# The last unit pair of a stage multiplied by token halves, with the norms and the next pair in halves behind it

## Chip, cores and metric

The kernel runs on one core of one Trainium2 chip. The metric is the device time of one execution in microseconds. The trace comes from one profiled execution; TensorE (PE), Vector (DVE), ScalarE (ACT), Pool (POOL) and the DMA queue of SyncE (SP) are its engines.

## What is computed

Two layers of a diffusion trunk on 512 latent and 128 context tokens, model width 1024, feed-forward width 2816, all in fp32. Of the reference, what matters here:

```python
def trunk_layer(x, mod, g_mix_pre, g_mix_post, g_ffn_pre, g_ffn_post, w_ffn_in, w_ffn_conv, w_ffn_out, mixer):
    shift1, scale1, gate1, shift2, scale2, gate2 = mod
    h = rmsnorm(x, g_mix_pre) * (1 + scale1) + shift1
    y, ctx_state = mixer(h)
    x = x + gate1 * rmsnorm(y, g_mix_post)
    h = rmsnorm(x, g_ffn_pre) * (1 + scale2) + shift2
    x = x + gate2 * rmsnorm(conv_ffn(h, w_ffn_in, w_ffn_conv, w_ffn_out), g_ffn_post)
    return x, ctx_state
```

`mod` is silu(c) times a weight of 1024 by 6144 per layer, once with the conditioning of the latent tokens and once with that of the context tokens. Layer 0's mixer pools and attends over all tokens, layer 1's attends in windows and neighbourhoods.

## The kernel before

The residual `x`, the normed `h` and the sublayer's result `y` lie in SBUF feature-major: 128 partitions, eight chunks (1024 features), 640 tokens. An fp32 product is made of three products of rounded parts: high by high, high by low, low by high. A **unit** is 128 rows of a stage's output: for every chunk k six matmuls, three products for each half of 320 tokens. The first half goes to `bankA[s]`, the second to `bankB[s]`, with s = 0 or 1 for even and odd units. The stages of a layer are its input projection ("in"), the mixer's output projection ("mix", eight units), and, for two halves of the feed-forward width, "fin0", "fout0", "fin1", "fout1" (22 units of eight chunks and eight units of eleven chunks, by turns).

Weights come by SP's queue into `raw` (two slots). ScalarE makes the rounded high part `whi` (L560), Vector the low part `wlo` (L890). ScalarE and Vector also drain the banks (L597, L967; L1274 and L1275 where a unit is added to `y`) and work on what they drain. Vector makes the modulation as well, in layer 0: a row of chunks loaded by SP, each multiplied with the activated c by two instructions with a sum (`mod_chunk`, L904). They are spread over the units of the stages; SP loads the next chunk when an earlier one has been used (`s_mused`).

Each engine has its own instruction list written out by hand, with semaphores between them; within an engine the order is that of the list. Where a stage ends in a norm (layer 0 and 1, after mix and after fout1), these steps follow one another, each on all 640 tokens:

- ScalarE squares each unit's row of `y` (L604), Vector adds the squares of units 0 to 6 into `acc` (L1289). When all eight units are multiplied, TensorE sums `acc` and the eighth square over features with a matrix of ones (`stat_added` L1660, `stat` L1651). ScalarE takes the root (L610), Vector the reciprocal (L984), and TensorE spreads it over the partitions (L1671).
- Vector scales the rows of `y`, and Vector and Pool add them to `x` (`post_norm`: L990, L1032, L1024; Pool L1525 for chunks 1, 3, 5).
- ScalarE squares the rows of `x`, TensorE sums them, and root, reciprocal and spread follow again.
- Row by row in two buffers: Vector scales `x` (L990), ScalarE applies scale and shift (L631, latent and context tokens by two instructions), Pool casts to the high part of `h` (L1475), Vector subtracts for the low part (L1012). TensorE multiplies the first unit pair of the next stage row by row as they come (`first_pair`, `pair_chunk` L1727 and L1728). The stage's third unit has weights of its own (`third`, L1600 and L1601) and begins when the first pair is done.

At the end of the program the summed rows of `x` are stored by SP.

Of the kernel before, what the change touches and what calls it, by code (L numbers as in the profile page):

```python
# [31 lines left out]
P = 128  # L32
# [31 lines left out]
ADDED = ((0, "mix"), (0, "fout1"), (1, "mix"), (1, "fout1"))  # L64
THIRD = [UNITS[p][0] + 2 for p in ((0, "in"), (0, "mix"), (0, "fin0"), (1, "in"), (1, "mix"), (1, "fin0"))]
# [58 lines left out]
def program(nc, a, o):  # L124
    with ExitStack() as ctx:
# [44 lines left out]
        csilu = sb("csilu", [P, 2 * KD])  # L170
        cst = sb("cst", [P, KD, 4], F32R)
# [44 lines left out]
        assert pos[0] <= region_f + 2 * FH * NT * 4  # L216
        third_hi = at("third_hi", [P, KD * P], F32R, region_f + 4 * 3840)
# [21 lines left out]
        gated_home = {1: tn[1], 3: hf[1], 5: tn[1]}  # L239
# [32 lines left out]
        inverse_rows = psf[:, 2048:2048 + NT]  # L272
        key_inverse = [psf[:, 3072:3072 + NT], psf[:, 2048:2048 + NT]]
# [17 lines left out]
        s_cwsilu = sem("wide_c_activated")  # L291
# [14 lines left out]
        s_stat = sem("square_summed")  # L306
        s_std = sem("deviation_ready")
# [114 lines left out]


        @block.sync
        def _(sp):
# [5 lines left out]
            sp.dma_start(cvec[:, :], a["cvec"]).then_inc(s_cvec, 16)  # L431

# [10 lines left out]
            sp.dma_start(cwide0[:, :, :].rearrange("p a n -> p (a n)"), a["cwide"]).then_inc(s_cwide, 16)  # L443
# [28 lines left out]
            sp.dma_start(cwide1[:, :, :].rearrange("p a n -> p (a n)"), a["cwide"]).then_inc(s_cwide, 16)  # L472
# [24 lines left out]
            def half(pairs, n0, w0, m0, d0, ffl):  # L497
# [26 lines left out]
                for s in range(2):  # L524
                    wide(n + 8 + s, s, w8, w0 + 2 * pairs + s, 8)
                    sp.wait_ge(s_mused, 2 * s + m + 13)
                    for b in range(2):
                        chunk_in(2 * s + m + 13 + b, b, ring1)
# [3 lines left out]
            sp.wait_ge(s_mused, 53)  # L532
            chunk_in(53, 1, ring1)
            wide(53, 1, w8, 45, 8)
            half(9, 54, 46, 54, 8, 22)
# [11 lines left out]
            for k in range(KD):  # L547
                sp.wait_ge(s_tu, 56 + k + 3)
                sp.dma_start(o["x"][:, k * NT:(k + 1) * NT], x[:, k, :]).then_inc(s_outx, 16)
            sp.wait_ge(s_out, 16 * 4)  # L550
            sp.wait_ge(s_outx, 16 * KD)
# [3 lines left out]
        def _(act):  # L555
# [26 lines left out]
            def run(phase, evac, first=None):  # L582
# [5 lines left out]
                if knext == kk:  # L588
# [10 lines left out]
            def square(k, n, src, s, out=None):  # L599

                act.wait_ge(s_stat, k + (8 * n + 1))

                act.nop(nofuse=True)
                nc.scalar.activation(sq[s] if out is None else out, src, ACT.Square).then_inc(s_sq, 1)  # L604

            def deviation(n):
                act.wait_ge(s_stat, 8 * n + 10)
                if n:
                    act.wait_ge(s_row, n)
                nc.scalar.activation(std[:, 0:5], token_sums[:, :, 0], ACT.Sqrt, bias=EPS).then_inc(s_std, 1)  # L610

            def load_sqrt():

                nc.scalar.activation(std[:, 5:6], ident[:, 0:1], ACT.Sqrt, bias=EPS)

            def pre_norm(layer, which, begun=False):
# [3 lines left out]
                hidx = 8 * (2 * layer + which // 2)  # L620
                if not begun:
                    deviation(n)
                with act.Fori(0, KD // 2) as h:
                    for s in range(2):
                        act.wait_ge(s_t, 2 * h + (8 * n + s + 1))
                        act.wait_ge(s_hl, 2 * h + (hidx + s + 1))
# [10 lines left out]
            def post_norm(layer, which, squares):  # L637
                n = norm_index(layer, which)
                if layer == 0:
                    act.wait_ge(s_mused, 26 if which == 1 else 80)  # L640
                deviation(n)
                if squares:
                    with act.Fori(0, 4) as h:
                        for s in range(2):
                            act.wait_ge(s_tu, 2 * h + (8 * n + s + 3))
                            square(2 * h + s, n + 1, chunk(x, 2 * h + s), s)

            act.wait_ge(s_cvec, 16)
            nc.scalar.activation(csilu[:, :], cvec[:, :], ACT.Silu).then_inc(s_csilu, 1)
            act.wait_ge(s_csilu, 1)  # L650
            nc.scalar.activation(cst[:, :, 0:2], csilu[:, :].rearrange("p (k s) -> p k s", s=2),
                                 ACT.Copy).then_inc(s_cst, 1)
            for m in range(16):
# [12 lines left out]
                if m == 14:  # L666
                    deviation(0)
# [5 lines left out]
            pre_norm(0, 0, True)  # L673
            hi_third(2)

            def wide_silu(cwide, n):
                act.wait_ge(s_cwide, 16 * n)
                nc.scalar.activation(cwide[:, :, :], cwide[:, :, :], ACT.Silu).then_inc(s_cwsilu, 1)

            wide_silu(cwide0, 1)  # L680
            load_sqrt()


# [97 lines left out]
            def y_phase(phase, norm, copies, squares):  # L781
                u0, n = UNITS[phase]

                def f(h, s, u):
                    if copies:
                        copy_a(part(y, 2 * h + s, 0, HT), s)
                    if squares:
                        act.wait_ge(s_fa, u + 3)
                        act.wait_ge(s_fb, u + 3)
                        square(2 * h + s, norm, chunk(y, 2 * h + s), s)  # L790

                def first(h, s, u):
# [4 lines left out]
                    square(s, norm, chunk(y, s), s, acc if s == 0 else sq[s])  # L797
# [1280 lines left out]
```

## Time and profile before

| | us |
|---|---|
| median of 3 runs | 1690.62 |
| lowest, highest | 1690.41, 1691.84 |
| profiled execution, its own time | 1695.22 |
| its span, first to last instruction | 1693.4 |

| engine | busy us | share of the span |
|---|---|---|
| TensorE | 1592.8 | 94% |
| Vector | 1091.1 | 64% |
| ScalarE | 669.6 | 40% |
| Pool | 153.8 | 9% |

The mean granted clock of TensorE is 0.974 of full. The chain of work that ended last lies on TensorE for 83% of the span, on Vector for 6%, on ScalarE for 2%. All times in the rows below are of the one profiled execution, which took longer than the median of the runs; a start is counted from the first instruction. In the waits and timelines, `[4.46 <-DVE work L1289]` means that the engine was idle for 4.46 us before the instruction and what ended it.

### The profile page before, as it was taken

To read this page: it belongs to the slowest core of one execution; us is meant where nothing else is said; L and a number is where in the kernel's file an instruction comes from. 1 tells how busy PE (TensorE), PEld (TensorE's weight loads), DVE (VectorE), ACT (ScalarE), POOL (GpSimd) and SP (SyncE) were. 2 spreads that over 40 slices of the span, in tenths; PEclk is the share of its full clock that TensorE was granted. 3 is DMA by queue.
4 is the path that set the end of the run, shared out by engine and by line. 5 is a ranking of instruction groups with operands and counts; after the bars stand their busy time and mean duration, and the time that the engine had idled before them with its cause. 6 is when DMAs were issued, how large, how long until landed. Compare 5 with 4: busy or idle time off the path is not lost.

```text
span 1693.4 us, 31680 instructions
## 1 busy us (share of the span) xinstructions
PE 1592.8 (94%) x11837; PEld 1532.6 (91%) x11837; DVE 1091.1 (64%) x2060; ACT 669.6 (40%) x1138; POOL 153.8 (9%) x165
## 2 busy tenths in 40 slices
PE   7899999789999999999889989989899999999996
PEld 4898788789999999999889877789799999999995
DVE  5897777867777767778762248853766631566634
ACT  6523764254442134442241147643544421344410
POOL 1533000020000000000110213400200000000001
PEclk9999999999999999999999989999899999999998
DMA  9332003413334533345322110102022222222221
GB/s 361 97 124 82 26 2 140 158 38 112 111 121 160 191 109 112 112 132 205 126 94 74 50 60 8 45 26 75 14 86 75 82 72 69 75 74 74 81 69 62
DMA packets 43779, 160.41 MB, mean 95 GB/s; under 512 B 5184, under 2 KB 6208, under 8 KB 43440
## 3 DMA queue, kind: packets, MB, share of 16 engines
q1 hardware_dynamic: 40896, 152.00, 27.5%
q0 software_dynamic: 1584, 6.38, 1.1%
q8 instruction: 53, 0.87, 0.2%
q10 hardware_dynamic: 1216, 0.92, 0.2%
q14 instruction: 30, 0.25, 0.0%
HBM read 155.74 MB, written 3.54 MB: 94 GB/s over the span
## 4 chain that ended last, share of the span: by engine, by line
PE 83%; DVE 6%; issue 3%; ACT 2%; POOL 0%; ACTq 0%; POOLq 0%; DVEq 0%
PE ps L1587 29%; PE ps L1588 29%; PE ps L1787 4%; PE ps L1816 3%; PE ps L1635 3%; PE ps L1802 3%; PE ps L1651 2%; PE ps L1727 2%; PE ps L1728 1%; PE ps L1613 1%; PE ps L1614 1%; DVE ring L904 1%; DVE work L990 1%; PE ps L1600 1%; PE ps L1601 1%
## 5 line engine op out<-in xcount | busy, mean ns | idle before, releaser
L560 ACT ACTIVATE whi<-raw 128x1024 fp32r<-128x1024 f32 (+1 forms) x160 | 179.4, 1123 | 534.8 <-PE ps L1588 488.4
L1587 PE MATMUL ps<-hh,whi 128*128 128x320 f32 x880 | 272.0, 309 | 1.1 <-DVE wlo L890 1.1
L1588 PE MATMUL ps<-hl,whi 128*128 128x320 f32 x880 | 271.9, 309 | 0.0
L1587 PE MATMUL ps<-hh,wlo 128*128 128x320 f32 x880 | 271.9, 309 | 0.0
L1588 PE MATMUL ps<-hh,wlo 128*128 128x320 f32 x880 | 271.9, 309 | 0.0
L1588 PE MATMUL ps<-hh,whi 128*128 128x320 f32 x880 | 271.9, 309 | 0.0
L1587 PE MATMUL ps<-hl,whi 128*128 128x320 f32 x880 | 271.9, 309 | 0.0
L890 DVE TENSOR_TENSOR wlo<-raw,whi 128x1024 fp32r<-128x1024 f32 (+1 forms) x160 | 208.9, 1308 | 58.9 <-ACT whi L560 58.7
L1587 PEld LDWEIGHTS ps<-hh,whi 128*128 128x128 f32 x880 | 165.2, 188 | 1.4 <-DVE wlo L890 1.4
L1588 PEld LDWEIGHTS ps<-hh,whi 128*128 128x128 f32 x880 | 165.2, 188 | 0.0
L1588 PEld LDWEIGHTS ps<-hh,wlo 128*128 128x128 f32 x880 | 165.2, 188 | 0.0
L1588 PEld LDWEIGHTS ps<-hl,whi 128*128 128x128 f32 x880 | 165.2, 188 | 0.0
L1587 PEld LDWEIGHTS ps<-hl,whi 128*128 128x128 f32 x880 | 165.2, 188 | 0.0
L1587 PEld LDWEIGHTS ps<-hh,wlo 128*128 128x128 f32 x880 | 165.2, 188 | 0.0
L967 DVE COPY work<-ps 128x192 f32<-128x192 f32 (+1 forms) x180 | 49.6, 318 | 75.5 <-PE ps L1588 72.0
L815 ACT ACTIVATE work<-work,wconv 128x642 f32<-128x642 f32 x88 | 73.5, 836 | 54.8 <-DVE work L967 36.5
L1587 PE MATMUL ps<-ffh,whi 128*128 128x320 f32 x308 | 95.2, 309 | 0.0
L1588 PE MATMUL ps<-ffh,whi 128*128 128x320 f32 x308 | 95.2, 309 | 0.0
L1587 PE MATMUL ps<-ffl,whi 128*128 128x320 f32 x308 | 95.2, 309 | 0.0
L1588 PE MATMUL ps<-ffl,whi 128*128 128x320 f32 x308 | 95.2, 309 | 0.0
L1587 PE MATMUL ps<-ffh,wlo 128*128 128x320 f32 x308 | 95.2, 309 | 0.0
L1588 PE MATMUL ps<-ffh,wlo 128*128 128x320 f32 x308 | 95.2, 309 | 0.0
(262 smaller groups left out, 3336.9 us busy)
## 6 DMA issues: line engine op xcount, KB each, us to landing
raw<-in_w SPq DMA_DIRECT2D x134, 512.0 KB, 3.6
work<-in_wmodt SPq DMA_DIRECT2D x54, 512.0 KB, 3.7
raw<-in_w SPq DMA_DIRECT2D x32, 704.0 KB, 4.2
ring<-in_wmodt SPq DMA_DIRECT2D x26, 512.0 KB, 3.8
work<-in_wmod SPq DMA_DIRECT2D x16, 512.0 KB, 6.1
work<-in_rpb POOLq DMA_DIRECT2D x8, 448.0 KB, 4.4
x<-in_x SPq DMA_DIRECT2D x8, 320.0 KB, 6.6
out_x<-x SPq DMA_DIRECT2D x8, 320.0 KB, 2.2
```

Source lines behind the costliest of these rows:

```text
L560: nc.scalar.activation(whi[:, s, 0:kk * P], raw[:, s, 0:kk * P], ACT.Copy).then_inc(s_hi, 1)
L815: nc.scalar.activation(cb[s], ub[s][:, 1:1 + CW], ACT.Copy, scale=wconv[:, bass.ds(2 * h + (2 * f0 + s), 1), 1]).then_inc(s_c1, 1)
L890: V.tensor_tensor(wlo[:, s, 0:kk * P], raw[:, s, 0:kk * P], whi[:, s, 0:kk * P].bitcast(F32), ALU.subtract).then_inc(s_lo, 1)
L967: last = V.tensor_copy(dst, bankB[s][:, f:f + n])
L1587: T.matmul(bankA[s], slot(w, s, k), h[:, k, 0:HT], start=st, stop=sp_)
L1588: last = T.matmul(bankB[s], slot(w, s, k), h[:, k, HT:NT], start=st, stop=sp_)
L1635: last = T.matmul(out, h[:, k, t * P:(t + 1) * P], w[:, :, k * P:(k + 1) * P], start=k == 0 and n == 0, stop=k == KD - 1 and n == 2)
L1651: ins = T.matmul(token_sums[:, t, :], sq[s][:, t * P:(t + 1) * P], onesd[:, :], start=first and t in (0, 4), stop=last and t in (3, 4))
L1727: T.matmul(bankA[s], slot(w, s, k), h[:, k, 0:HT], start=st, stop=sp_)
L1787: ins = T.matmul(scores_of(job, c, c + w), q[job.rows, job.q0:job.q0 + P], k[job.rows, k0:k0 + w], start=n == 0, stop=n == 2)
L1802: T.transpose(turned_probs[half][:, c:c + P], pb[j % 4][:, c:c + P], ident[:, :])
L1816: T.matmul(values_bank[job.rows, 0:P], v[:, t, job.v_col:job.v_col + DH], pts[:, job.half, c:c + P], start=i == 0, stop=i == len(keys) - 1)
```

## The change

The last two units of the stages that end in a norm leave the loop. Their products come in the order unit 6 first half, unit 7 first half, unit 6 second half, unit 7 second half. TensorE's sums of squares are made for each half, in between: those of `acc` (units 0 to 5 now) after the first half of unit 6, those of the last two units for the first half in the midst of unit 6's second half. The spread of the first half's reciprocal stands between the two second halves. Scaling, sums into `x` (Vector and Pool), squares of `x` and the rows of the next "fin0" are instructions on 320 tokens, first all eight rows of the first half, then of the second. The start of layer 1 keeps whole rows. Part of the modulation's chunks move: the two of the mix's seventh unit in layer 0 go to fin0's first pairs, two of fout1's to the end of fout0. The activation of c, which ScalarE made twice on a copy spread over all partitions, is made once on a small array, stored to DRAM, and loaded spread. `x` is stored by halves.

The core of the diff:

```diff
 # TensorE
+            def sum_tiles(g, rows, first, last):
+                for i, c in enumerate(TILES):
+                    ins = T.matmul(half_sums[g][:, i, :], rows[:, HT * g + c:HT * g + c + P], onesd[:, :],
+                                   start=first and i == 0, stop=last and i == 2)
+                return ins
...
+            def x_sums(b, g):
+                pe.wait_ge(s_std, 4 * b + g + 2)
+                for k in range(KD):
+                    pe.wait_ge(s_xsq, 16 * b + 8 * g + k + 1)
+                    sum_tiles(g, sq[k % 2], k == 0, k == KD - 1).then_inc(s_xst, 1)
+            def last_pair(phase, b, kk, hi, lo):
...
+                for s in range(2):
+                    pe.wait_ge(s_lo, u + s + 1)
+                    pe.wait_ge(s_fa, u + s + 1)
+                    pe.wait_ge(s_fb, u + s + 1)
+                    for k in range(kk):
+                        ins = rows(s, 0, k)
+                    ins.then_inc(s_ha, 1)
+                    if s == 0:
+                        pe.wait_ge(s_acc, 5 * b + 5)
+                        for g in range(2):
+                            sum_tiles(g, acc, True, False)
+                for k in range(kk):
+                    ins = rows(0, 1, k)
+                    if k == kk // 2:
+                        for s in range(2):
+                            pe.wait_ge(s_ysq, 4 * b + s + 1)
+                            done = sum_tiles(0, sq[s], False, s == 1)
+                        done.then_inc(s_sums, 1)
+                ins.then_inc(s_unit, 1)
+                spread(b, 0, False)
+                for k in range(kk):
+                    ins = rows(1, 1, k)
+                    if k == kk // 2:
+                        pe.wait_ge(s_ysq, 4 * b + 3)
+                        sum_tiles(1, sq[0], False, False)
+                ins.then_inc(s_unit, 1)
+                pe.wait_ge(s_ysq, 4 * b + 4)
+                sum_tiles(1, sq[1], False, True).then_inc(s_sums, 1)
+                spread(b, 1, False)
+                if b < 3:
+                    x_sums(b, 0)
+                    spread(b, 0, True)
+                    x_sums(b, 1)
+                    if b == 1:
+                        spread(b, 1, True)
...
+            def first_pair_halves(u0, n, b):
...
+                for i in range(2 * KD):
+                    g, k = i // KD, i % KD
+                    pe.wait_ge(s_hl, PRE[n] + i + 3)
...
+                    if i == 5:
+                        spread(b, 1, True)
 # ScalarE
+            def last_pair(layer, which, copies):
...
+                for s in range(2):
+                    if copies:
+                        act.wait_ge(s_ha, 2 * b + s + 1)
+                        copy_a(part(y, LAST + s, 0, HT), s)
+                    act.wait_ge(s_acc, 5 * b + 4 + s)
+                    half_square(s, 0)
+                half_deviation(b, 0, False)
+                half_square(0, 1)
+                if b < 3:
+                    hi(0, KD, u // 2 + 1)
+                half_square(1, 1)
+                half_deviation(b, 1, False)
+                if b < 3:
+                    hi(1, KD, u // 2 + 1)
...
+                    for g in range(2):
+                        x_squares(b, g)
+                        if g == 0 or which == 3:
+                            half_deviation(b, g, True)
 # Vector
+            def last_pair(layer, which, adds, finish=None):
...
+                if finish is not None:
+                    finish()
+                half_reciprocal(b, 0, False)
+                second_half(0)
+                post_half(layer, which, 0, lambda: second_half(1))
+                if b < 3:
+                    for s in range(2):
+                        lo(s, KD, u + s + 2)
+                half_reciprocal(b, 1, False)
+                post_half(layer, which, 1, lambda: half_reciprocal(b, 0, True) if b < 3 else None)
...
                 def after(h, s):
-                    if s == 1:
+                    if isinstance(h, int) and h == 0 and half == 0:
+                        if s == 1:
+                            mod_chunk(24, 2, 4, ring0_late, cwide1, product1)
+                            mod_chunk(25, 3, 4, ring0_late, cwide1, product1)
+                    elif isinstance(h, int) and h == 1 and half == 0:
+                        mods(s)
+                    elif s == 1:
                         mods(h)
 # SP
             wide(20, 0, w8, 20, 8)
-            sp.wait_ge(s_mused, 22)
+            wide(21, 1, w8, 21, 8)
+            sp.wait_ge(s_mused, 24)
             for b in range(2):
-                chunk_in(24 + b, 2 + b, ring0)
-            for n in (21, 22, 23, 24):
+                chunk_in(24 + b, 2 + b, ring0_late)
+            for n in (22, 23, 24):
                 wide(n, n % 2, w8, n, 8)
-            sp.wait_ge(s_t, 24)
             chunk_in(26, 1, ring1)
```

In it b counts the boundaries (0 and 1 in layer 0, 2 and 3 in layer 1) and g the token halves; `lo` and `hi` are the low and high parts of the next stage's first weights; `post_half` is `post_norm` on one half.

## Rows read from the trace of the kernel before

**Rows 1.** The page, its first part: each engine's busy time, share and instructions.

```profile
PE 1592.8 (94%) x11837; PEld 1532.6 (91%) x11837; DVE 1091.1 (64%) x2060; ACT 669.6 (40%) x1138; POOL 153.8 (9%) x165
```

**Rows 2.** The waits of TensorE: us in total, times, longest.

```profile
PE ps L1727 <- DVE hl L1012: 19.1, 5, 5.2
```

**Rows 3.** Timeline (start, duration, engine, line), last pair of layer 1's mix.

```profile
1164.05 1.06 ACT L560 ACTIVATE whi<-raw 128x1024 fp32r<-128x1024 f32 x1 [4.75 <-PE ps L1588]
...
1166.37 0.83 DVE L1289 TENSOR_TENSOR work<-work 128x640 f32<-128x640 f32 x1
...
1171.09 1.06 ACT L560 ACTIVATE whi<-raw 128x1024 fp32r<-128x1024 f32 x1 [4.75 <-PE ps L1588]
...
1177.76 1.27 PE L1660 MATMUL ps<-onesd,work 128*128 128x128 f32 x10
```

**Rows 4.** Timeline behind it, up to the third unit of layer 1's fin0.

```profile
1188.55 11.53 PE L1651 MATMUL ps<-onesd,work 128*128 128x128 f32 x80 [3.82 <-ACT work L604]
...
1195.55 0.74 ACT L604 ACTIVATE work<-x 128x640 f32 x1 [0.52 <-PE ps L1651]
...
1197.91 0.74 ACT L604 ACTIVATE work<-x 128x640 f32 x1 [0.43 <-PE ps L1651]
...
1205.33 0.83 DVE L1012 TENSOR_TENSOR hl<-work,hh 128x640 f32 x1 [1.79 <-POOL hh L1475]
...
1206.30 0.54 PE L1727 MATMUL ps<-hh,whi 128*128 128x320 f32 x1 [4.35 <-DVE hl L1012]
...
1207.13 1.20 ACT L631 ACTIVATE work<-work,mod,coef 128x512 f32<-128x512 f32 x2 [1.76 <-DVE work L990]
...
1218.97 0.82 DVE L1012 TENSOR_TENSOR hl<-work,hh 128x640 fp32r<-128x640 f32 x1 [0.78 <-POOL hh L1475]
...
1222.17 0.39 PE L1600 MATMUL ps<-hh,third_hi 128*128 128x320 f32 x1
```

**Rows 5.** Timeline of layer 0 from its mix into fin0.

```profile
321.02 0.82 DVE L1289 TENSOR_TENSOR work<-work 128x640 f32<-128x640 f32 x1
...
328.93 2.33 PE L1660 MATMUL ps<-onesd,work 128*128 128x128 f32 x10 [4.46 <-DVE work L1289]
...
356.61 0.61 PE L1727 MATMUL ps<-hh,whi 128*128 128x320 f32 x1 [4.34 <-DVE hl L1012]
...
373.39 0.39 PE L1600 MATMUL ps<-hh,third_hi 128*128 128x320 f32 x1 [0.99 <-DVE work L967]
```

**Rows 6.** Timeline from layer 0's fout1 into layer 1.

```profile
814.70 0.82 DVE L1289 TENSOR_TENSOR work<-work 128x640 f32<-128x640 f32 x1
...
824.12 1.38 PE L1660 MATMUL ps<-onesd,work 128*128 128x128 f32 x10
...
846.88 1.55 DVE L990 TENSOR_TENSOR work<-x,ps 128x640 f32<-128x640 f32 x2 [1.47 <-PE ps L1671]
```

**Rows 7.** Timeline behind the last unit of all.

```profile
1672.81 1.27 PE L1660 MATMUL ps<-onesd,work 128*128 128x128 f32 x10
...
1688.85 1.93 DVE L1024 SCALAR_TENSOR_TENSOR x<-work,coef,x 128x512 f32<-128x512 f32 x4
```

**Rows 8.** Windows in sums of squares: busy time of each engine, granted clock, DMA.

```profile
1190.00:1192.00 2.00, 2.00 (x11) 2.00 (x11) 1.90 (x5) 0.85 (x2) 1.54 (x1) 0.50 0.00 0
...
1198.00:1200.00 2.00, 2.00 (x19) 1.89 (x17) 0.00 (x0) 0.65 (x1) 0.00 (x0) 1.00 0.00 0
```

**Rows 9.** Vector's lines by form: total us, mean ns, idle before.

```profile
L904 DVE SCALAR_TENSOR_TENSOR product<-work,cwide 128x1024 f32<-128x1024 f32 x54 | 66.0, 1222 | 26.3 <-DMA work<-in_wmodt 24.6
...
L967 DVE COPY y<-ps 128x320 f32<-128x320 f32 x20 | 9.8, 488 | 50.4 <-PE ps L1588 32.3 <-PE ps L1728 14.5 <-PE ps L1601 3.7
```

**Rows 10.** Pool's lines by form.

```profile
L1475 POOL CAST hh<-work 128x640 f32 x32 | 24.7, 770 | 104.2 <-ACT work L631 104.2
```

**Rows 11.** Vector at the start of layer 0's fin1, with its idle time before.

```profile
599.03 0.56 DVE L967 COPY work<-ps 128x192 f32<-128x192 f32 x2 [4.73 <-PE ps L1588]
```

**Rows 12.** SP's queue at the start.

```profile
0.75 0.39 SPq L431 DMA_DIRECT2D cvec<-in_cvec  x1
```

More of the change, by code:

```diff
@@ L635, in pre_norm, with pre_norm_halves @@
                         last.then_inc(s_tu, 1)
[L637 to L646, printed above, removed]
+            def pre_norm_halves(layer):
+                n, b = norm_index(layer, 2), boundary(layer, 1)
+                for i in range(2 * KD):
+                    g, k = i // KD, i % KD
+                    act.wait_ge(s_t, PRE[n] + i + 1)
+                    act.wait_ge(s_hl, PRE[n] + i + 1)
+                    for st, f, t in segments(g):
+                        last = nc.scalar.activation(hf[k % 2][:, f:t], tn[k % 2][:, f:t], ACT.Identity,
+                                                    scale=coef[:, layer, st, 2, k:k + 1],
+                                                    bias=mod_col(layer, 3, st)[:, k:k + 1])
+                    last.then_inc(s_tu, 1)
+                    if i == 1:
+                        half_deviation(b, 1, True)
@@ new lines, in post_half, with gated, add @@
+            def post_half(layer, which, g, between):
+                b = boundary(layer, which)
+                dve.wait_ge(s_row, 4 * b + g + 2)
+                def gated(k):
+                    if k in (5, 7):
+                        x_added(dve, b, g, k - 4)
+                    elif k > 3:
+                        x_added(dve, b, g, k - 4)
+                    for st, f, t in segments(g):
+                        last = V.scalar_tensor_tensor(
+                            out=gated_home[k % 4][:, f:t], in0=y[:, k, f:t], scalar=coef[:, layer, st, which, k:k + 1],
+                            in1=half_inverse[g][:, f - HT * g:t - HT * g], op0=ALU.mult, op1=ALU.mult)
+                    last.then_inc(s_g, 1)
+                def add(k):
+                    dve.wait_ge(s_g, 16 * b + 8 * g + k + 1)
+                    V.tensor_tensor(in_half(x[:, k, :], g), in_half(x[:, k, :], g), in_half(gated_home[k % 4], g),
+                                    ALU.add).then_inc(s_xd, 1)
@@ new lines, in last_pair, with second_half @@
+            def last_pair(layer, which, adds, finish=None):
+                phase = (layer, "mix" if which == 1 else "fout1")
+                u, b = u0_of(phase) + LAST, boundary(layer, which)
+                def second_half(s):
+                    dve.wait_ge(s_unit, u + s + 3)
+                    yb = part(y, LAST + s, HT, HT)
+                    if adds:
+                        V.tensor_tensor(yb, bankB[s], yb, ALU.add).then_inc(s_fb, 1)
+                    else:
+                        copy_b([yb], s)
+                if adds:
+                    for s in range(2):
+                        dve.wait_ge(s_ha, 2 * b + s + 1)
+                        ya = part(y, LAST + s, 0, HT)
+                        V.tensor_tensor(ya, bankA[s], ya, ALU.add).then_inc(s_fa, 1)
+                if finish is not None:
[8 more added lines that the diff above has]
+                post_half(layer, which, 1, lambda: half_reciprocal(b, 0, True) if b < 3 else None)
@@ L1913, in ffn @@
                     else:
-                        y_units((layer, "fout1"), norm_index(layer, 3))
-            def stats(n):
-                for k in range(KD):
-                    stat(n, k, k % 2)
-                spread(n)
-            y_units((0, "mix"), 1)
-            stats(2)
+                        y_units((layer, "fout1"), boundary(layer, 3))
+            y_units((0, "mix"), 0)
             ffn(0)
-            stats(4)
             u1 = UNITS[(1, "in")][0]
-            first_pair(u1, 16)
+            first_pair(u1, PRE[4])
             dense_pairs_after(u1 + 2, 5)
```

440 lines of the change are left out of this document (252 added, 188 removed).

## The prediction

> **What bounds the kernel now.** The page first: TensorE is busy 94% of the span and Vector 64% [rows 1], so only time in which TensorE waits can be won, or added. The waits of its queue come next: the largest group is the first pair of a stage waiting for low halves that Vector makes, 19.1 us in five waits [rows 2]. These lie at the boundaries that the change rewrites; I therefore read the timeline of all four.
>
> A unit of eight chunks takes 7.04 us (two units' starts on ScalarE, 1164.05 and 1171.09) [rows 3]: 48 products at 0.147 us. A unit of eleven chunks has 66, so 9.7 us. The undisturbed boundary is that of layer 1, mix to fin0: unit 7 ends at 1177.76, the first row reaches the multiplications at 1206.30, and the third unit starts at 1222.17 [rows 3, 4]. At layer 0 the same points are 324.47 (328.93 less the 4.46 idle before it), 356.61 and 373.39 [rows 5]. Into layer 1's first stage unit 7 ends at about 824.1 and the rows are scaled from 846.88 [rows 6]. At the end unit 7 ends at 1672.81 and the last sum into x at 1690.78 [rows 7]. Vector's backlog differs: the fifth add of squares is done at 1167.20 in layer 1 [rows 3], but only at 321.84 and 815.52 in layer 0 [rows 5, 6], where modulation products of 1.22 us each [rows 9] stand ahead of it.
>
> I cost each boundary in three stretches: A up to the end of unit 7, B from there to the first row of h, C over the first pair's rows.
>
> **Stretch A, the last pair by halves.** The products are the same in number, in another order. New on TensorE's path are 36 sum and spread instructions that stand between them; before they lay behind unit 7. At the full clock 19 such instructions go in 2.00 us [rows 8], 0.105 each: 36 x 0.105 = +3.8 at every boundary (a little more with the switches: 4.0 in layer 1).
>
> The new wait: after the first half of unit 6 TensorE sums the added squares of units 0 to 5, so it needs the fifth add. Everything behind it in TensorE's order waits too, the half of unit 7 first. In layer 1 unit 6 starts at 1163.65, its half ends 3.52 later at 1167.17, and the add is done at 1167.20: no wait. In layer 0's mix unit 6 starts at 310.39 (324.47 - 2 x 7.04), so its half ends at 313.91 to 314.05 (queueing), and the add comes at 321.84: 7.8 us of wait. Nothing in the change takes work off Vector ahead of that add; the products of the seventh unit that leave the stage stand behind it. In layer 0's fout1 unit 6 starts at 804.7, its half (33 products) ends at 809.6, the add comes at 815.52: 5.9 us. After idle stretches of about 4 us the granted clock shows 0.50 [rows 8], that is 1.2 of 2.4 GHz: 11 sum instructions in the 2 us against 19. The gap before that row was 3.82 us [rows 4]; these two waits are longer. I add 1.9 us after each, as if some 4 us of work went at half pace; the lower end is nothing, the upper 4, since the clock was at 0.50 up to 1192 at least, and by 1198 it was full [rows 8]. A: +13.8 (7.9 + 1.9 + 3.8, rounded with the queueing) at layer 0's mix, +11.9 at its fout1, +4.0 at layer 1's mix, +3.9 at the end.
>
> **Stretch B, the chain behind unit 7.** What is left after unit 7 is the second half of its row. Copy, square, six sums: 0.69 with the release, 0.44 and 0.2, six at 0.105 and their release: 2.3 us. On ScalarE the high part of the next weights follows the root and costs 1.06 [rows 3]; on Vector both low parts (about 1.2 each) now stand ahead of the second reciprocal, which so comes at 4.9, and the spread is done at 5.9. The half sums into x and the gated products lie beside it. Only behind this spread does TensorE sum the squares of x, first half and then second. Whole rows took 2.36 us for two (squares at 1195.55 and 1197.91) [rows 4]; a half row saves half a square and four sums of 0.105, so 1.62 for two, 0.81 each: 16 x 0.81 = 13.0, against 11.53 for the eight whole rows [rows 4]. With root, reciprocal and spread of the first half between (1.5), the sums end at 20.4. ScalarE makes the first half's rows of h behind all 16 squares, in its order, so that the first half gains nothing: first row at 21, 22.0 with about 1 us of half clock. Before, this stretch was 28.5 in layer 1 and 32.1 in layer 0 (there the last add came late): -6.5 and -10.1. Into layer 1's first stage whole rows need both halves: 22.8 as now, 0. At the end there is no norm behind: chain 3.9, then eight half rows on Vector and Pool, 5.6, so 9.5 against 18.0: -8.5.
>
> **Stretch C, the first pair.** The rows go round Vector (scale), ScalarE (scale and shift), Pool (cast), Vector (subtract). Between first and last subtraction lie 13.64 us [rows 4], three rounds of 4.05 for two rows and 1.5. In such a round ScalarE's two pieces take 1.20 [rows 4], Pool's cast 0.77 [rows 10], Vector's two operations 0.82 each, changes of engine the rest. Half rows halve the columns, not the starts: Vector 0.40 and 0.49 (0.49 for a 320-column copy [rows 9]), ScalarE about 0.6 in the first half and 0.9 in the second, where latent and context tokens still need two pieces, Pool 0.46 (estimates). Rounds: 2.5 and 2.8 for two half rows. Seven rounds and 0.9, with 0.4 for the second half's reciprocal and spread between: 19.8, +6.2 at two boundaries. The last half row has six matmuls less behind it, -0.5 at layer 1; at layer 0 the third unit also waited 0.99 for a copy behind the activation of the wide c [rows 5], which is gone: -1.4. The other end is TensorE's own pace, 6 x 0.147 = 0.88 for a half row: then C adds nothing.
>
> The Trainium skill speaks against this part: "VectorE: DVE Perf Modes", section "The TRN2 errata — SBUF-src ops pay a fixed extra latency per instruction", says that such operations pay a fixed cost each, so many small tiles pay it many times, and advises tiles of 512 columns or more. By its formula a 320-column operation costs an estimated 0.49, as the row of 488 ns has it; if every half operation paid that in full, the round would be about 0.1 longer and the sum 1.2 us more. That hangs on the page alone; my sum takes the start-to-start spacing.
>
> **Moved and small.** Two products' chunks go from the mix's seventh unit to fin0's first two pairs: one more there at each, two products of 1.22 on a Vector that is nearly full in these pairs (a pair takes TensorE 14.08). I take part of it as absorbed: +1.5 (0 to 2.4). Two go from fout1's seventh unit to the end of fout0, where Vector idles 4.73 [rows 11]: 0, and about 0.1 were that cover gone. On SP's queue a weight load is moved ahead of a wait for products, and fout0's new pair of loads waits behind products that are consumed early; the weights behind it have a whole unit, 7 us, to land: 0, and were that cover gone, TensorE would wait for one load at the stage's start. The row of c, its activation and its store and re-read lie ahead of work that needs them at the first products; SP issues one more small load, 0.39 for such a one [rows 12]: +0.4 (0 to 1). Sixteen stores in place of eight: they follow the adds, 0 (0 to 0.5).
>
> **Sum.** Layer 0's mix: 13.8 - 10.1 + 6.2 - 1.4 + 1.5 = +10.0. Layer 1's start: 11.9 + 0 = +11.9. Layer 1's mix: 4.0 - 6.5 + 6.2 - 0.5 = +3.2. End: 3.9 - 8.5 = -4.6. Start: +0.4. Together +20.9. The profiled execution was 1695.22, of which 1693.4 is span; it stands 4.6 above the median of 1690.62. The sum is made of differences within it, so 1716.1 for an execution like it, and 1711 beside the median.
>
> **Rivals.** *The backlog is gone* (not slower): Vector's products are done earlier and the fifth add is ready when the half of unit 6 ends. Then both waits (13.8), their slow clock (3.8) and fin0's 1.5 vanish, 19.1 in all: +1.8, 1692.4. It decides only if both waits go, and below the point where they still cost 3 us together. Against it stand the adds that end at 321.84 and 815.52 with products directly ahead of them; for it, that those products also wait for their loads, 24.6 us in all [rows 9], whose order on SP's queue is changed. 0.12.
>
> *Half rows at TensorE's pace:* if the starts overlap, C adds nothing at two boundaries, -12.4: 1699. For it speaks that Vector's own work is under 0.9 for a half row; against it, that the present round is the sum of four engines' steps round two buffers, and the buffers stay two. 0.10.
>
> *The clock:* gaps of some 4 us are followed by half pace [rows 8], and the halves cut one stretch of products by more waits. Half pace for four microseconds more at each of four boundaries costs 2 a time: +8, 1719. 0.10. The Trainium skill ("TensorE: Matmul & The Clock Gate", section "HAM oscillation — how this bites in real kernels") also has the clock fall in such gaps and warns of kernels that fall again and again.
>
> **How the numbers follow.** The forecast has 0.68: 1711, its own range 1704 to 1718 (both ends of the clock's term, of C's starts and of fin0's). 0.2% is 3.4 us, about what a measurement here can tell from no change. Faster than 1687.2 takes the first rival and cheaper chains in B besides, or several of my terms wrong at once: 0.07. Within 0.2%: the rest of the first rival, 0.08. Slower: 0.85. The range, 1697 to 1721, takes in the second and third rival and leaves out the first, 0.12, with some of the third's upper tail.
>
> **What would show it.** Right: in the waits a line of a sum instruction for Vector's add, two waits of 6 to 8 us at layer 0 and none in layer 1; first to last subtraction about 20 us; the end's chain 9 to 10 us. Wrong: those two waits absent or below 2 us, the first pair's rows every 0.9 us, or a first row of h later than 22 us after unit 7, which would mean that the squares of x cost more than 0.81 each.

## The result, and the profile after

The changed kernel takes 1713.42 us (median of 4, 1710.56 to 1714.76), the kernel before 1691.22 on the same chip (4 runs): a ratio of 1.0123, interval 1.0109 to 1.0137. It is slower by 22 us; 1711, slower, was forecast. The profiled execution took 1713.73 with a span of 1711.9.

The page's first part, as in [rows 1]: TensorE has 18 us more of busy time and the same share.

```profile
PE 1610.4 (94%) x11963; PEld 1544.3 (90%) x11963; DVE 1096.5 (64%) x2147; ACT 674.8 (39%) x1189; POOL 162.9 (10%) x193
```

The waits of TensorE (total, times, longest). L1814 is the sum of squares, L1824 the spread of a reciprocal, L1933 whole rows of the first pair.

```profile
PE ps L1814 <- DVE work L1430: 13.1, 2, 8.0
...
PE ps L1933 <- DVE hl L1089: 10.3, 3, 5.2
...
PE ps L1824 <- DVE std L1104: 10.1, 8, 2.6
...
PE ps L1814 <- ACT work L722: 9.1, 4, 5.7
```

The first line is the predicted one: two waits for Vector's add (L1430), 8.0 and 5.15. The line of [rows 2] has gone from 19.1 to 10.3, since two of its five waits now go by halves, with lines of their own.

**Layer 0, mix into fin0.** Timeline of the changed kernel:

```profile
321.70 2.93 PE L1814 MATMUL ps<-onesd,work 128*128 128x128 f32 x12 [7.97 <-DVE work L1430]
...
339.51 0.94 PE L1814 MATMUL ps<-onesd,work 128*128 128x128 f32 x6 [1.15 <-ACT work L722]
...
343.02 1.65 PE L1824 MATMUL ps<-ident,std 128*128 128x128 f32 x6 [2.58 <-DVE std L1104]
...
358.88 0.49 DVE L1119 TENSOR_TENSOR hl<-work,hh 128x320 fp32r<-128x320 f32 x1 [4.33 <-POOL hh L1633]
...
359.52 0.39 PE L1957 MATMUL ps<-hh,whi 128*128 128x320 f32 x1 [0.74 <-DVE hl L1119]
...
376.50 0.49 DVE L1119 TENSOR_TENSOR hl<-work,hh 128x320 fp32r<-128x320 f32 x1 [0.35 <-POOL hh L1633]
...
379.04 0.39 PE L1759 MATMUL ps<-hh,third_hi 128*128 128x320 f32 x1 [0.81 <-DVE work L1060]
```

Unit 7 ends at 338.36 (339.51 less 1.15), before at 324.47. The first row of h is multiplied at 359.52, 21.2 later (32.1 before), and the third unit starts at 379.04, 19.5 behind that (16.8 before) [rows 5]. From the first to the last low half go 17.6 us; the whole rows took 13.64 (layer 1's, [rows 4]).

**Into layer 1.** Timeline of the changed kernel; L1683 is Pool's sum into x, L1171 the second half of unit 6 or 7 added to y (here of unit 7), L1082 the scaling of layer 1's first rows:

```profile
821.51 2.72 PE L1814 MATMUL ps<-onesd,work 128*128 128x128 f32 x11 [5.15 <-DVE work L1430]
...
843.32 0.92 POOL L1690 DMA_DIRECT2D qk<-in_kctx  x1 [466.85 <-PE ps L1842]
...
844.24 0.55 POOL L1691 DMA_DIRECT2D v<-in_vctx  x1
...
844.81 2.48 POOL L1683 TENSOR_TENSOR x<-x,work 128x320 f32<-128x320 f32 x3
...
845.71 0.55 DVE L1142 SCALAR_TENSOR_TENSOR work<-y,coef,ps 128x320 f32<-128x320 f32 x1 [4.97 <-POOL x L1683]
...
847.57 0.48 DVE L1171 TENSOR_TENSOR y<-ps,y 128x320 f32<-128x320 f32 x1
...
848.67 1.65 PE L1814 MATMUL ps<-onesd,work 128*128 128x128 f32 x6 [5.65 <-ACT work L722]
...
852.88 1.43 PE L1824 MATMUL ps<-ident,std 128*128 128x128 f32 x5 [2.56 <-DVE std L1104]
...
870.90 1.55 DVE L1082 TENSOR_TENSOR work<-x,ps 128x640 f32<-128x640 f32 x2 [1.03 <-PE ps L1824]
```

Here is what the forecast did not have. TensorE waits at the predicted add (5.15), but then 5.65 more at 848.67 for the square of unit 7's second half, and that wait goes back over Vector's sum at 847.57, which makes that half, to Vector's gated row at 845.71, idle 4.97 for Pool. Pool's sums of the first half stand in its list behind two loads of context keys and values, and these behind a wait for the whole of fout1 (466.85 idle, ended by TensorE). Before, nothing was lost by that order: the sums came after the last unit anyway.

**Layer 1, mix into fin0, and the end:**

```profile
1203.91 0.94 PE L1814 MATMUL ps<-onesd,work 128*128 128x128 f32 x6 [1.14 <-ACT work L722]
...
1207.42 1.44 PE L1824 MATMUL ps<-ident,std 128*128 128x128 f32 x5 [2.58 <-DVE std L1104]
...
1224.95 0.38 PE L1957 MATMUL ps<-hh,whi 128*128 128x320 f32 x1 [0.46 <-DVE hl L1119]
...
1244.47 0.38 PE L1759 MATMUL ps<-hh,third_hi 128*128 128x320 f32 x1 [0.81 <-DVE work L1060]
...
1699.31 0.49 DVE L1171 TENSOR_TENSOR y<-ps,y 128x320 f32<-128x320 f32 x1 [1.46 <-PE ps L1842]
...
1708.68 0.88 DVE L1149 TENSOR_TENSOR x<-x,work 128x320 f32<-128x320 f32 x2
```

Unit 7 ends at 1202.77; the first row comes 22.2 later (28.5 before), the third unit 19.5 after that (15.9 before) [rows 3, 4]. At the end unit 7 is done at about 1699.1 and the last sum at 1709.56: 10.5 us, 18.0 before [rows 7].

**Where the time went.** ScalarE makes the high part of each unit's weights, in both kernels in the same order; between the boundaries, layer 1's mixer apart, the difference of the two starts settles to within 0.1 us, so the steps in it are what each boundary costs. Two such pairs, around layer 0's mix; before:

```profile
310.51 1.06 ACT L560 ACTIVATE whi<-raw 128x1024 fp32r<-128x1024 f32 x1 [1.40 <-PE ps L1588]
...
401.90 1.06 ACT L560 ACTIVATE whi<-raw 128x1024 fp32r<-128x1024 f32 x1 [2.76 <-PE ps L1588]
```

and after:

```profile
310.32 1.06 ACT L605 ACTIVATE whi<-raw 128x1024 fp32r<-128x1024 f32 x1 [1.54 <-PE ps L1747]
...
408.60 1.07 ACT L605 ACTIVATE whi<-raw 128x1024 fp32r<-128x1024 f32 x1 [0.42 <-PE ps L1747]
```

The difference goes from -0.19 to +6.70: 6.9 us, fin0's moved products with it. The same for all boundaries, and for the kernels of the experiments (each profiled execution against that of the kernel before):

```
                         L0 mix   into L1   L1 mix   end
forecast                  +10.0     +11.9     +3.2   -4.6
changed kernel             +6.9     +17.0     +1.6   -3.8
e1 Pool's sums first       +7.8     +11.2     +1.6   -3.8
e2 sums later              -0.3      +8.2     +1.8   -3.8
e3 adds first              +0.2      +8.1     +1.8   -3.8
e4 whole rows              +9.0     +18.1     +2.8   -3.8
e5 reciprocal first        +3.6     +14.3     -2.5   -3.4
e6 four moved steps        -1.9      +1.3     -2.5   -3.6
e7 and squares between     -3.5      -0.2     -4.1   -3.8
e8 halves at the end only   0.0       0.0      0.0   -3.8
```

The four of the changed kernel add up to 21.7, the medians differ by 22.2. Where a kernel has the changed kernel's own instructions at a boundary, its column still differs from that one's by up to 1.1 (e1's first, e4's second), so differences of about 1 us in a single column say little. The third is the steadiest: 1.6 to 1.8 in four kernels.

The two profiled spans differ by 18.5 only: the execution of before lost 2.9 more in layer 1's mixer, where the change moved nothing. Behind a wait of 2.48 us for Vector's low parts its value products start 0.21 us apart there, at a granted clock of 0.50, one row of it:

```profile
957.57 0.41 PE L1635 MATMUL ps<-wlo,hh 128*128 128x256 f32 x1
```

while the changed kernel's, behind a wait of 2.49, start 0.12 apart:

```profile
981.57 0.28 PE L1794 MATMUL ps<-whi,hh 128*128 128x256 f32 x1
```

The time up to layer 0's mix also differs between kernels that share that part: the shift against before is -0.2 in the changed kernel and -5.1 in e1. So the span of a single execution is no measure of these steps; the ratios of the runs and the table are.

### The profile page after: what moved, and what is told of

It reads as the page before. It is cut to its first block, busy times and chain, and to the rows that moved or that the text cites. A ratio compares the mean times of both kernels' runs of the same rounds, so it can differ in the third digit from the quotient of the medians.

```text
span 1711.9 us, 31691 instructions
## 1 busy us (share of the span) xinstructions
PE 1610.4 (94%) x11963; PEld 1544.3 (90%) x11963; DVE 1096.5 (64%) x2147; ACT 674.8 (39%) x1189; POOL 162.9 (10%) x193
## 4 chain that ended last, share of the span: by engine, by line
PE 79%; DVE 8%; issue 3%; ACT 2%; DMA 1%; POOL 1%; ACTq 0%; DVEq 0%; POOLq 0%; SPq 0%
PE ps L1746 26%; PE ps L1747 26%; PE ps L2010 4%; PE ps L1842 4%; PE ps L2039 3%; PE ps L1814 3%; PE ps L1794 3%; PE ps L2025 3%; DVE work L996 2%; DMA work<-in_wmodt 1%; DVE wlo L982 1%; DVE ring L996 1%; PE ps L1933 1%; PE ps L1934 1%; PE ps L1773 1%
## 5 line engine op out<-in xcount | busy, mean ns | idle before, releaser
L1746 PE MATMUL ps<-hh,whi 128*128 128x320 f32 x848 | 262.2, 309 | 1.4 <-DVE wlo L982 1.4
L1747 PE MATMUL ps<-hh,wlo 128*128 128x320 f32 x848 | 262.0, 309 | 0.0
L1746 PE MATMUL ps<-hh,wlo 128*128 128x320 f32 x848 | 262.0, 309 | 0.0
L1746 PE MATMUL ps<-hl,whi 128*128 128x320 f32 x848 | 262.0, 309 | 0.0
L1747 PE MATMUL ps<-hl,whi 128*128 128x320 f32 x848 | 262.0, 309 | 0.0
L1747 PE MATMUL ps<-hh,whi 128*128 128x320 f32 x848 | 262.0, 309 | 0.0
L1746 PEld LDWEIGHTS ps<-hh,whi 128*128 128x128 f32 x848 | 159.2, 188 | 2.0 <-DVE wlo L982 2.0
L1747 PEld LDWEIGHTS ps<-hh,whi 128*128 128x128 f32 x848 | 159.2, 188 | 0.0
L1747 PEld LDWEIGHTS ps<-hl,whi 128*128 128x128 f32 x848 | 159.2, 188 | 0.0
L1746 PEld LDWEIGHTS ps<-hl,whi 128*128 128x128 f32 x848 | 159.2, 188 | 0.0
L831 ACT ACTIVATE pb<-pb,stat 128x640 f32<-128x640 f32 (+3 forms) x140 | 92.1, 660 | 5.4 <-DVE stat L1319 3.2
L1462 DVE SCALAR_TENSOR_TENSOR work<-work,wconv 128x642 f32<-128x642 f32 x88 | 78.1, 887 | 19.5 <-ACT work L909 19.4
L1683 POOL TENSOR_TENSOR x<-x,work 128x320 f32<-128x320 f32 x24 | 24.4, 1022 | 682.6 <-DVE work L1142 682.6
L1465 DVE SCALAR_TENSOR_TENSOR work<-work,wconv 128x642 f32<-128x642 f32 x88 | 78.1, 887 | 11.5 <-DVE work L1462 4.7
L1814 PE MATMUL ps<-onesd,work 128*128 128x128 f32 x432 | 63.8, 306 | 22.4 <-DVE work L1430 13.1
L1814 PEld LDWEIGHTS ps<-onesd,work 128*128 128x128 f32 x432 | 59.7, 216 | 25.9 <-DVE work L1430 13.6
```

What stands on the lines that cost most here:

```text
L831: nc.scalar.activation(probs, probs, ACT.Exp, bias=negm, scale=-1.0, accum_out=sums[:, job.unit, half:half + 1]).then_inc(s_p, 1)
L1462: V.scalar_tensor_tensor(out=cb[s], in0=ub[s][:, 0:CW], scalar=wconv[:, bass.ds(cu, 1), 0], in1=cb[s], op0=ALU.mult, op1=ALU.add).then_inc ...
L1465: V.scalar_tensor_tensor(out=cb[s], in0=ub[s][:, 2:UW], scalar=wconv[:, bass.ds(cu, 1), 2], in1=cb[s], op0=ALU.mult, op1=ALU.add).then_inc ...
L1746: T.matmul(bankA[s], slot(w, s, k), h[:, k, 0:HT], start=st, stop=sp_)
L1747: last = T.matmul(bankB[s], slot(w, s, k), h[:, k, HT:NT], start=st, stop=sp_)
L1814: ins = T.matmul(half_sums[g][:, i, :], rows[:, HT * g + c:HT * g + c + P], onesd[:, :], start=first and i == 0, stop=last and i == 2)
```

## The experiments

All ratios are against the kernel before on the same chip; the changed kernel stands at 1.0123.

**e1: Pool's sums ahead of its loads**

```diff
+            post_norm(1)
             pool.wait_ge(s_unit, UNITS[(1, "in")][0] + 2)
             pool.dma_start(qk[:, 8:13, CTX0:PR0], a["kctx1"]).then_inc(s_ctx1, 16)
             pool.dma_start(v1[:, 4, :], a["vctx1"]).then_inc(s_ctx1, 16)
-            post_norm(1)
```

> Pool's sums of the first token half into x at layer 0's end stand ahead of its wait for the whole of fout1 and the two context loads, instead of behind them. Theory: that wait held Vector's sixth gated row for 4.97 us and so the copy of unit 6's second half; the boundary into layer 1 becomes 4 to 6 us shorter, about 1708 us against 1713.4, and Vector's wait for Pool there falls below 0.5 us. Rival: Vector's own list is what is late there (first half behind the products), so the wait only changes its name: less than 1 us.

1708.86 us, 1.0094 (1.0081 to 1.0107): 4.9 us gone. The table has 5.8 less at that boundary (17.0 to 11.2), and 0.9 more at layer 0's mix, where nothing was edited. The rows of layer 1 are scaled 22.8 behind unit 7, as before the change [rows 6]. Pool's timeline has the first half's sums while unit 7 is still multiplied, and its loads behind all six:

```profile
833.94 1.06 POOL L1683 TENSOR_TENSOR x<-x,work 128x320 f32<-128x320 f32 x1 [461.46 <-DVE work L1142]
...
849.15 1.04 POOL L1683 TENSOR_TENSOR x<-x,work 128x320 f32<-128x320 f32 x1 [0.52 <-DVE work L1142]
...
850.13 0.92 POOL L1691 DMA_DIRECT2D qk<-in_kctx  x1
```

The order in Pool's list was the cause, not Vector's. (The expectation speaks of unit 6; the held sum is that of unit 7's second half.)

**e2: the sums of the added squares later**

```diff
-                    if s == 0:
-                        pe.wait_ge(s_acc, 5 * b + 5)
-                        for g in range(2):
-                            sum_tiles(g, acc, True, False)
                 for k in range(kk):
                     ins = rows(0, 1, k)
                     if k == kk // 2:
+                        pe.wait_ge(s_acc, 5 * b + 5)
+                        for g in range(2):
+                            sum_tiles(g, acc, True, False)
```

> TensorE's twelve sums of the added squares move from behind unit 6's first half to the middle of unit 6's second half, at all four boundaries. Theory: the two waits for Vector's fifth add (8.0 and 5.2 us) fall to about 2.5 and 0, and about 2 us of half clock behind each go with them: 12 to 14 us, about 1700. Rival: Vector's backlog comes back one step later, as a wait for the first reciprocal: under 7 us, above 1706.

1698.46 us, 1.0033 (1.0021 to 1.0046): 15 us gone, a little over the expected 12 to 14. The waits for the add are not in the list any more. In layer 0's mix one of 2.5 us has come in their place, ahead of unit 7's first half, which the longer wait had covered:

```profile
PE ps L1842 <- ACT y L645: 2.5, 1, 2.5
```

The view names ScalarE's drain that ended last, but that one is of unit 6's first half (unit 5's was drained at 310.54). What the program waits for here are unit 5's banks and the low part of unit 7's weights, and that low part is done at 314.99, just before TensorE starts at 315.04:

```profile
313.77 1.22 DVE L982 TENSOR_TENSOR wlo<-raw,whi 128x1024 fp32r<-128x1024 f32 x1
```

It stands in Vector's list behind products too: so much of the rival, Vector's backlog met at another place, came true. It stays in e6 and e7.

**e3: adds ahead of the products**

```diff
                 def after_added(h, s):
-                    if mods is not None:
-                        mods(h, s)
                     if 2 * h + s > 0:
                         add_square(2 * h + s, s)
+                    if mods is not None:
+                        mods(h, s)
```

> Vector adds a unit's squares ahead of that unit's modulation products, not behind them; nothing else moves. Theory: the fifth add in layer 0's mix is done about 4.9 us earlier, in fout1 more than 4: the two waits fall to about 3 and under 0.5 us, with some of the slow clock: 10 to 13 us, about 1702. Rival: the adds then wait for ScalarE's squares, the products slide and the low parts of the weights with them: under 5 us.

1698.24 us, 1.0034 (1.0021 to 1.0047): 15 us, the same as e2 by the other end. One wait of the two is left, as long as expected:

```profile
PE ps L1814 <- DVE work L1430: 3.2, 1, 3.2
```

Taking away what stood ahead of the add and taking away the early need of it give the same gain, so that the products ahead of the add were what TensorE waited for.

**e4: whole rows in fin0's first pair.** Rows of 640 tokens as into layer 1: `pre_norm`, `high_part` and `first_pair` in place of their halves at both mix boundaries, behind the spread of both halves.

```diff
-            pre_norm_halves(0)
+            half_reciprocal(0, 1, True)
+            pre_norm(2)
...
-                        first_pair_halves(u0, norm_index(layer, 2), boundary(layer, 1))
+                        first_pair(u0, PRE[norm_index(layer, 2)])
```

> The first pair of fin0 is undone: whole rows of h behind both halves' sums, as the start of layer 1 has them; everything else as changed. By the forecast's working (half rows cost 6.2 us more from first to last, and whole rows start 4 us later) this is 1 to 2 us faster at each of two boundaries, about 1710. By the rows of the changed kernel (17.6 us from first to last low half, first at 20.5 behind unit 7) the halves are the better by about 1 us each: about 1715 to 1717.

1717.30 us, 1.0145 (1.0131 to 1.0160): slower by 3.9 us; the table has 2.1 and 1.3 of it at the two boundaries. By the forecast's working it would have been faster; that fell. Timeline of layer 0:

```profile
338.24 0.94 PE L1815 MATMUL ps<-onesd,work 128*128 128x128 f32 x6 [1.15 <-ACT work L722]
...
363.13 0.61 PE L1933 MATMUL ps<-hh,whi 128*128 128x320 f32 x1 [4.26 <-DVE hl L1088]
...
375.57 0.83 DVE L1088 TENSOR_TENSOR hl<-work,hh 128x640 fp32r<-128x640 f32 x1 [0.79 <-POOL hh L1627]
...
379.99 0.38 PE L1760 MATMUL ps<-hh,third_hi 128*128 128x320 f32 x1
```

Behind the end of unit 7 (337.09) the first row comes at 26.0 in place of 21.2, and the third unit at 42.9 in place of 40.7. By itself the halved pair is the better one. Only a part of that is the rows: the last one is ready 39.3 behind unit 7, in the changed kernel 38.6. Behind the wait of 4.26 the granted clock is at 0.50 (windows from 363.00 to 367.00), while the halves run at 1.00, and the third unit starts 3.6 behind the last whole row, 2.05 behind the last half row.

**e5: the second reciprocal ahead of the low parts**

```diff
+                half_reciprocal(b, 1, False)
                 if b < 3:
                     for s in range(2):
                         lo(s, KD, u + s + 2)
-                half_reciprocal(b, 1, False)
```

> One step of the changed kernel moved: Vector takes the reciprocal of the second half ahead of the two low parts of the next weights, not behind them. Theory of the forecast: TensorE waits 2.6 us for that reciprocal at three boundaries because the low parts (1.2 us each) stand ahead of it; about 2 us go at each, 5 to 6 in all, about 1708 us where the changed kernel has 1713.4. Rival: the low parts then hold up the second half's gated rows and all behind them just as long: under 2 us.

1703.67 us, 1.0069 (1.0056 to 1.0082): 9 us, more than the 5 to 6 expected; 3.3, 2.7 and 4.1 at the three boundaries. The waits for a reciprocal went from 10.1 in all to

```profile
PE ps L1824 <- DVE std L1104: 3.8, 8, 0.5
```

that is 2.1 at each. At layer 1's mix, where 2.0 more went, the rest is the clock; into layer 1 the mean granted clock of the stretch is 0.83 in both kernels, and the 0.6 more is within the spread. In the changed kernel at layer 1's mix the wait of 2.58 at 1207.42 is followed by half clock, and in the window from 1213.40 it is full (window, busy times of PE, PEld, DVE, ACT, POOL, then the granted clock, the DMA share and GB/s):

```profile
1207.40:1209.40 2.00, 1.98 (x9) 1.98 (x10) 0.29 (x1) 0.00 (x0) 0.00 (x0) 0.50 0.70 258
...
1213.40:1215.40 2.00, 2.00 (x19) 1.91 (x18) 0.50 (x2) 1.03 (x4) 1.04 (x1) 1.00 0.03 8
```

With the step moved, the same place has the full clock:

```profile
1200.20:1202.20 2.00, 1.72 (x13) 1.56 (x14) 2.00 (x2) 1.42 (x3) 0.00 (x0) 1.00 0.00 0
```

**e6 and e7: the steps together.** e6 has the edits of e1, e2, e3 and e5.

> The changed kernel with four moved steps together: Pool's sums ahead of its loads, the sums of the added squares in the middle of unit 6's second half, Vector's adds ahead of the products, the second reciprocal ahead of the low parts. If each takes away its own wait, 5 + 17 (both waits whole) + 5 go: about 1687, 3 to 6 us under the kernel before. If the waits cover one another, above 1692.

1684.71 us, 0.9956 (0.9944 to 0.9969). e1, e2 and e5 alone took away 0.0029, 0.0090 and 0.0054 of the ratio, 0.0173 together; all four took 0.0167. So these gains add within their intervals, and e3's adds nothing that can be told once e2 is there.

e7 also interleaves the squares of x with the first pair, at the mix boundaries:

```diff
 # ScalarE, pre_norm_halves
+                x_squares(b, 1, range(3))
                 for i in range(2 * KD):
                     g, k = i // KD, i % KD
+                    if 0 < i < 6:
+                        x_squares(b, 1, (i + 2,))
...
 # TensorE, first_pair_halves
+                for k in range(4):
+                    x_sum(k)
                 for i in range(2 * KD):
                     g, k = i // KD, i % KD
+                    if 0 < i < 5:
+                        x_sum(i + 3)
```

> As the four moved steps together, and at the two mix boundaries ScalarE's squares of the second half of x, and TensorE's sums of them, stand between the first half's rows of the first pair, not ahead of them. Theory of the forecast (the first half gains nothing because its rows wait behind all 16 squares): the first row comes 3 to 5 us earlier, part of it lost since ScalarE then does 1.1 us for each half row: 3 to 6 us less than without, about 1683. Rival: the rows are slowed by as much as they start earlier: within 2 us of it.

1678.40 us, 0.9917 (0.9904 to 0.9930): 14 us under the kernel before and 6 under e6. Of it the table has 1.6 at each of the two boundaries, and 1.5 into layer 1, where nothing was edited. There the clock fell in the profiled execution of e6 and not in that of e7, behind the same waits of 1.14 and 0.47 us. Windows at the same place, 4.3 us behind unit 7, e6 and then e7 (columns as above):

```profile
826.00:828.00 2.00, 2.00 (x12) 2.00 (x11) 2.00 (x7) 0.47 (x1) 0.28 (x1) 0.50 0.78 231
```

```profile
827.20:829.20 2.00, 2.00 (x19) 1.87 (x18) 2.00 (x7) 0.98 (x3) 0.32 (x1) 1.00 0.76 229
```

So about 3 us are shown to be the step's; the rest of the 6 is not traced to it. Timeline of layer 1's mix:

```profile
1176.51 0.94 PE L1816 MATMUL ps<-onesd,work 128*128 128x128 f32 x6 [1.15 <-ACT work L725]
...
1189.32 0.49 DVE L1121 TENSOR_TENSOR hl<-work,hh 128x320 fp32r<-128x320 f32 x1 [0.84 <-POOL hh L1635]
...
1208.87 0.49 DVE L1121 TENSOR_TENSOR hl<-work,hh 128x320 fp32r<-128x320 f32 x1 [0.35 <-POOL hh L1635]
...
1211.40 0.39 PE L1761 MATMUL ps<-hh,third_hi 128*128 128x320 f32 x1 [0.80 <-DVE work L1062]
```

Unit 7 ends at 1175.36, the first low half starts 14.0 later (17.5 in e6, 21.5 in the changed kernel), and first to last take 19.55 in place of e6's 17.7: 3.5 earlier and 1.9 slower, as the theory has it.

**e8: the kernel before with halves at the end alone.** The last pair, the sums into x and the stores of layer 1's fout1, on semaphores of their own.

```diff
+                if phase == TAIL:
+                    with pe.Fori(h0, LAST // 2) as h:
+                        for s in range(2):
+                            one(h, s)
+                    tail_pair()
+                    return
                 if phase in ADDED:
```

> The kernel before, with halves at the last boundary alone (last pair of layer 1's fout1, sums into x, stores). The forecast's term for it is -4.6 (3.9 for the sums between the products, -8.5 for the chain behind); the changed kernel's trace has -3.8. So about 1687 to 1688 where the kernel before has 1692. Rival: the sixteen stores and the smaller steps take back what the chain gives: within 1 us of the kernel before.

1690.84 us, 0.9985 (0.9976 to 0.9995; 12 runs): the trace has the changed kernel's -3.8, the runs -0.8 to -4.1. The end gains by itself, by less than the -4.6 of the forecast.

## Why the prediction was right, and where it was not

**Stretch A** was right in its parts (in layer 0 the terms that it names add up to 13.6 and 11.6; 13.8 and 11.9 were put down). Less the shift that was there already, unit 7 ended 14.1, 12.2, 4.3 and 4.0 us later than before at the four boundaries; 13.8, 11.9, 4.0 and 3.9 were worked out. The waits came out at 7.97 and 5.15 against 7.8 and 5.9, and e2 and e3 show by two ways that taking them away, with the clock behind them, is worth 15 us of the 22.

**Stretch B** was right where it was only a chain: -11.0 and -6.4 against -10.1 and -6.5. Into layer 1 the forecast had 0 and the trace has 27.9 (870.90 less 843.02, where the wait of 5.65 begins) against 22.8 [rows 6]: +5.1. The step that failed is "the half sums into x and the gated products lie beside it". They did not lie beside it there, as Pool's list had its sums behind a wait for the very unit that they were to run beside; the forecast went through the queues of SP and not through Pool's. e1 shows the 5 us. At the end the chain took 10.5 for 9.5: the second half's gated rows are two instructions each (1.25 us for two rows, where the first half's take 1.00), which the 5.6 us left out.

**Stretch C** had the right sign and was too large: 17.6 us from first to last low half, not 19.8, and +2.7 and +3.6 at the two boundaries, not +4.8 and +5.7. The mis-sized term is the round: about 2.1 us for two rows in the first half (2.5 forecast) and 2.4 in the second (2.8). A round is one row's way through its buffer, subtraction, scaling, scale and shift, cast, next subtraction. Timeline of layer 0, one turn of a buffer:

```profile
361.02 0.49 DVE L1119 TENSOR_TENSOR hl<-work,hh 128x320 fp32r<-128x320 f32 x1 [0.40 <-POOL hh L1633]
...
361.43 0.48 DVE L1114 TENSOR_TENSOR work<-x,ps 128x320 f32<-128x320 f32 x1
...
361.94 0.65 ACT L707 ACTIVATE work<-work,mod,coef 128x320 f32<-128x320 f32 x1 [0.64 <-DVE work L1114]
...
362.66 0.45 POOL L1633 CAST hh<-work 128x320 fp32r<-128x320 f32 x1 [0.83 <-ACT work L707]
...
363.14 0.49 DVE L1119 TENSOR_TENSOR hl<-work,hh 128x320 fp32r<-128x320 f32 x1 [0.34 <-POOL hh L1633]
```

The starts lie 0.41, 0.51, 0.72 and 0.48 apart, 2.12 in all, and the four durations alone make 2.07. The forecast's four steps made 1.95, near enough; what it added for the changes of engine, 0.55, came out at next to nothing. The Trainium skill's rule of a fixed price for each instruction ("VectorE: DVE Perf Modes", "The TRN2 errata — SBUF-src ops pay a fixed extra latency per instruction") agrees with the duration of a half operation, 0.48 to 0.49, but Vector's next one started 0.41 after it (361.02, 361.43). The rounds came out shorter than by the sum, not longer.

**fin0's products** cost 1.05 (6.70 less 5.65 at the third unit) against 1.5, the start nothing that can be told from its own spread.

So 1711 came out within 3 us partly by luck, by misses that offset one another: +5 for Pool's order and +1 at the end, not forecast, against -4 in C and -1 in layer 0's B. Of the signs that the forecast named, the end's chain (10.5, not 9 to 10), the first to last low half (17.6, not about 20) and the shorter of the two waits (5.15, not 6 or more) missed by a little. Layer 1's first row came at 22.2, past the 22 that was to mean dearer squares. That is the clock and not the squares: at full clock two squares of the second half took 1.55 us (1.62 in the forecast), at 0.50 one of the first half took 1.28, and in e5, with 2.1 us less of wait and the clock full throughout, the row came at 18.1. The first rival (the backlog is gone) and the second (rows at TensorE's pace) did not happen. Of the third, the clock, a part is in B: with the wait for the reciprocal 2.1 us shorter, e5 gained 3.3, 2.7 and 4.1 us, and at layer 1's mix, where that is clear of the spread, half clock cost as much again as the wait; the forecast had 1 us of it for the whole stretch.

What is open: whether fout1's moved chunks cost anything (0 was forecast; the table's columns can't tell), and where the runs of e7 gained the rest of their 6 us.

## What to carry to other kernels

When a step is moved so that it may run earlier, go through the list of every engine that takes part in it and look for a wait that was harmless only because it came earlier than the step's data; here a load on Pool's list held the first half back until the second was done. Where an in-order engine is to use a sum in the midst of its work, look up when the last addend is made in the trace, not in the program: the wait stood where Vector's modulation products were ahead of it, and moving the use by a few microseconds was worth as much as moving the products. Short waits at the hand-over between norms can be dear twice, once as a wait and once as slow clock behind. And where an instruction waits for several things, the one that the profile names need not be the one that held it: e2's new wait looked like ScalarE's and was Vector's.

## What was not expected of the hardware

Behind a wait of 2.58 us, with one of 1.14 shortly ahead of it, the granted clock stood at 0.50, and it was full again only in the window from 1213.40 (windows above). The same waits do not always have the same end. Into layer 1 the clock stood at 0.50 in e6 and at 1.00 in e7, behind waits of 1.14 and 0.47 us in both. And in layer 1's mixer a wait of 2.48 us was followed by products 0.21 us apart in one execution, one of 2.49 by products 0.12 apart in the other; with a second such wait, of 3.1 us, behind which the clock fell in both but for longer in the first, the two executions came to differ by 2.9 us.
